# Gates brought home earlier, and a bound on gathers in flight, in the PEER stage of a decoder layer on eight cores

## The chip, the cores and the metric

The kernel runs on all eight cores of one Trainium2 chip. Each core computes the whole layer for its 32 of the 256 tokens, with no exchange between cores. The metric is the device time of the slowest core in microseconds. Three runs of the kernel before took 452.0, 452.16 and 454.03 us; the median is 452.16.

## The reference

Everything up to the last stage is a mixer (sparse attention and a spatial gate) with one output projection. The change touches the last stage only, a retrieval layer over 16384 experts of one neuron each:

```python
def peer(h, w_query, sub_keys, expert_u, expert_v):
    q = jnp.einsum('btd,dq->btq', h, w_query).reshape(b_, t_, PEER_HEADS, 2, PEER_HALF)
    s = jnp.einsum('bthpc,pkc->bthpk', q, sub_keys)
    s1, i1 = lax.top_k(s[..., 0, :], 16); s2, i2 = lax.top_k(s[..., 1, :], 16)
    # the best 16 of the 256 sums s1 + s2, and their ids i1 * 128 + i2
    g = jax.nn.softmax(top_s, axis=-1)
    a = gelu(jnp.einsum('nd,nkd->nk', hx, expert_u[e])) * ge
    return jnp.einsum('nk,nkd->nd', a, expert_v[e])
```

With 8 heads and 16 picks, each token names 128 rows of `expert_u` and 128 rows of `expert_v`, 2048 floats (8 KB) each. A core's 32 tokens name 4096 rows of each.

## The kernel before

**Items, units, gathers.** The 4096 picks of a core are cut into 32 items of 128 (`ITEMS`), 16 in each of two units of four heads (`HALF` is 16). An item has two gathers of 128 rows, one of `peer_u` ("u5" is that of item 5) and one of `peer_v` ("v5"). GpSimd issues all 64 in the order of the list `GATHERS`: u0 to u11, then v0, u12, v1, u13 and so on in turns, and v20 to v31 at the end. A row that another pick of the core already names is fetched once; its other picks are left out of the gather, and their weights are added to the pick that holds the row, its "home". So a v gather can be used only once the weights have been brought home.

**Slots.** A gather lands in one of 16 slots of 1 MB. Slots 0 to 11 are the ring in which the weight tiles stood, 12 and 13 are extra, 14 and 15 are late ones that lie on the id row and its neighbour and come free when both units' `rows_once` are written (`once_ready`). `WIDER_AT` is the number of the gather that takes the first late one, 22 before. Every later gather goes into the slot used longest ago, after its last reader: `rows_turned` for a u, `v_used` for a v. GpSimd issues in order, so one gather that waits holds all behind it.

**TensorE** works through the list `USES`. For a u (`turn_rows`, line 737) it transposes the 128 rows in 16 pieces; ScalarE copies them out (line 1002); with the item before it, TensorE then takes the products with h (`take_dots`, line 747), and one more matmul (line 760) sums them over the four partial rows. For a v (`add_experts`, line 783) it multiplies the rows by `own_weight`, the gates times the gelu, and adds to the output bank. Before, `USES` has u0 to u15, then v0 to v4, then u16, v5, u17, v6 and on in turns.

**Names and homes.** VectorE picks the experts of a unit, TensorE spreads their names over all partitions (`spread_ids`, line 704, four groups of 4), ScalarE copies them to `id_row` (`ids_out`, line 981), and VectorE looks up each pick's home (`find_homes`), writes `rows_once` (line 1368) and, in `share_out` (line 1394), the spread weights of the unit. TensorE brings them home (`bring_home`, line 771, 96 matmuls of 32 columns for each unit), after the items in `HOME_STEPS`: 11 and 14 before. After the second, VectorE copies the two banks (line 1414) and multiplies item by item with the gelu (line 1418).

**Queues.** The weight tiles come through the queue of SyncE and are all in before the gathers have their full rate; the gathers go through the queue of GpSimd (line 1477). There is no planner: the order of each engine is that in which the code is written.

Of the kernel before, what the change touches and what calls it, by code (L numbers as in the profile page):

```python
# [77 lines left out]
HALF = OWN // 2  # L78
ITEMS = UNITS * HALF
SLOTS, EXTRA_SLOTS, LATE_SLOTS = RING, 2, 2  # L80
ALL_SLOTS = SLOTS + EXTRA_SLOTS + LATE_SLOTS
WIDER_AT = HALF + 6
PICKS = ITEMS * P
# [7 lines left out]
GATHERS += [("v", _i) for _i in range(ITEMS - U_ALONE, ITEMS)]  # L91
USES = [("u", _i) for _i in range(HALF)] + [("v", _i) for _i in range(HALF - U_ALONE)] + GATHERS[2 * HALF - U_ALONE:]
WHOLE_ITEMS = 6
IDS_STEP = 3
HOME_STEPS = (11, 14)
DOT_BUFS = 4
# [42 lines left out]
def peer_layer(nc, xT_in, attn_g_in, tiles, peer_u, peer_v, small_in, const_in, pe_in, ffn_rows_in, sg_b, bias_rows,  # L139
               out):  # L140
    with ExitStack() as ctx:
# [255 lines left out]
        def _(pe):  # L397
# [296 lines left out]

            def spread_ids(u):

                pe.wait_ge(picksT_out, u + 1)
                for b in range(4):
                    if u == 1 and b < 3:
# [10 lines left out]
            for u in range(UNITS):  # L710
                for i in range(8):
                    if u == 1 and i == 5:
                        turn_picks(0)
                    if u == 1 and i == 6:
                        spread_ids(0)
                    quarters(AT["query", 8 * u + i], bank[:, QUERY_BANK[u], 0:2 * KEYS],
                             lambda c: hnT[:, c % 4, OWN * (c // 4):OWN * (c // 4 + 1)], 2 * i, 2 * KEYS)
# [45 lines left out]
            def bring_home(u):  # L763
# [4 lines left out]
                for m in range(HALF):  # L768
                    for a in range(2):
                        for part in range(PARTS):  # L770
                            mm = pe.matmul(bank[:, SHARE_BANK[a], ITEMS * m:ITEMS * (m + 1)], at_row[u][:, m],  # L771
                                           spread[u][:, m, 2 * part + a], start=(u == 0 and m == 0 and part == 0),
                                           stop=(u == 1 and part == PARTS - 1), skip_group_check=True)
                if u == 1:
# [13 lines left out]
            for kind, i in USES:  # L788
                if kind == "u":
# [3 lines left out]
                    if i == IDS_STEP:  # L793
                        spread_ids(1)
                    if i >= 1:
                        take_dots(i - 1)
                    if i == IDS_STEP + 1:
                        sum_dots(0, i - 1)
                    if i > IDS_STEP + 1:
                        sum_dots(i - 2, i - 1)  # L800
# [11 lines left out]
        def _(act):  # L812
# [160 lines left out]

            def ids_out(u):

                if u == 1:
                    act.wait_ge(looked_back, 1)
                for k in range(4):
                    act.wait_ge(id_row_spread, 4 * u + k + 1)
# [4 lines left out]
            for u in range(UNITS):  # L984
# [6 lines left out]
                if u == 0:  # L991
                    soften(0)
                    picks_out(0)
                    ids_out(0)

# [23 lines left out]
            for i in range(ITEMS):  # L1019
# [3 lines left out]
                if i == IDS_STEP:  # L1023
                    ids_out(1)
                    soften(1)
                if i >= 1:
                    take_dots_out(i - 1)
                if i == IDS_STEP + 1:
                    activate(0, i - 1)
                if i > IDS_STEP + 1:  # L1030
                    activate(i - 2, i - 1)
# [5 lines left out]
        def _(dve):  # L1037
# [374 lines left out]
            dve.wait_ge(summed_up, 1)  # L1412
            for a in range(2):
                link(dve.tensor_copy(own_weight[:, HALF * a:HALF * (a + 1)].rearrange("p t n -> p (t n)"),
                                     bank[:, SHARE_BANK[a]]))
            for i in range(ITEMS):
# [7 lines left out]
        def _(pool):  # L1424
# [28 lines left out]
            for n, (kind, i) in enumerate(GATHERS):  # L1453
# [12 lines left out]
                else:  # L1466
# [3 lines left out]
                    else:  # L1470
                        pool.wait_ge(v_used, bi + 1)
                if kind == "u" and i < WHOLE_ITEMS:
                    pool.indirect_dma_start(slot[SLOT_OF[n]][:], None, peer_u,  # L1473
# [155 lines left out]
```

## Time and profile before

| | |
|---|---|
| runs, us | 452.0, 452.16, 454.03 |
| profiled execution, slowest core | 450.5 us |
| its span, core 4 | 448.7 us |
| spans of the other cores | 434.8 to 447.5 us |
| TensorE busy | 361.9 us (81%) |
| VectorE, ScalarE, GpSimd busy | 175.1, 175.6, 96.4 us |
| moved by DMA | 142.53 MB, mean 318 GB/s |
| queue of the gathers | 58.07 MB |

The profile is that of the slowest core, core 4, unless another is named. A span goes from a core's first to its last instruction; the time of an execution is a little longer. A matmul of float32 stands as two instructions in the timeline, a transpose as one. "Idle before <- X" names what ended the idle time ahead of a row; "issue" is a wait for nothing that the profile shows. The peer stage begins at about 250 us, where the last weight tiles land, and u0 is turned at 264.7 us.

### The profile page before, as it was taken

What the parts mean: (1) busy time and instruction counts of PE and PEld (TensorE: products, weight loads), DVE (VectorE), ACT (ScalarE), POOL (GpSimd) and SP (SyncE); (2) the same over time, 40 slices, a digit from 0 to 9 for tenths busy, and PEclk for the clock granted to TensorE, in tenths of its full rate; (3) what the DMA queues carried; (4) which work ended last, traced back from release to release, by engine and by line L of the source; (5) the groups of instructions that cost most, each with busy time, mean ns of one, the idle gap of its engine ahead of it and who ended that gap; (6) DMA issues with size and microseconds to landing.
All of it is one profiled execution on the core that took longest, in us unless ns stands there. A gap on an engine that the chain in (4) does not pass through costs nothing.

```text
span 448.7 us, 8769 instructions; the slowest of 8 cores (434.8 to 448.7 us)
## 1 busy us (share of the span) xinstructions
PE 361.9 (81%) x3782; PEld 251.6 (56%) x3782; DVE 175.1 (39%) x359; ACT 175.6 (39%) x325; POOL 96.4 (21%) x91
## 2 busy tenths in 40 slices
PE   0495999979988999885766773899889699999954
PEld 0463787668866784631212351788776367767511
DVE  3973133476677875111007297599002000000000
ACT  3631212157358873000001421887353256555300
POOL 1300000018700000000000525328203544443000
PEclk9998899989999999668656557899899999999979
DMA  7999999999999999999999999999972999999992
GB/s 230 335 334 328 337 343 339 313 332 339 341 336 345 341 339 341 326 343 335 347 343 342 337 329 336 337 337 329 339 271 75 302 337 335 343 335 335 340 293 86
DMA packets 23052, 142.53 MB, mean 318 GB/s; under 512 B 4736, under 2 KB 5393, under 8 KB 6198
## 3 DMA queue, kind: packets, MB, share of 16 engines
q1 hardware_dynamic: 11996, 83.27, 54.5%
q0 software_dynamic: 9216, 58.07, 38.4%
q10 hardware_dynamic: 1802, 0.63, 0.7%
q8 instruction: 30, 0.49, 0.4%
q14 instruction: 8, 0.07, 0.1%
HBM read 150.72 MB, written 0.28 MB: 337 GB/s over the span
## 4 chain that ended last, share of the span: by engine, by line
PE 46%; DMA 40%; issue 5%; DVE 4%; SPq 2%; ACT 2%; POOL 0%; ACTq 0%; POOLq 0%; DVEq 0%
DMA ring<-in_tiles 33%; PE bank L737 13%; PE bank L430 7%; DMA slot<-in_peer_v,rows_once 7%; PE bank L747 7%; PE bank L783 5%; PE bank L760 2%; PE bank L416 2%; PE bank L444 2%; PE bank L417 2%; PE bank L420 2%; DVE ring_lo L1074 1%; PE bank L771 1%; SPq L385 1%; PE bank L647 1%
## 5 line engine op out<-in xcount | busy, mean ns | idle before, releaser
L1002 ACT COPY rowsT<-bank 128x512 f32<-128x512 f32 x128 | 67.1, 608 | 45.2 <-PE bank L737 34.9
L737 PEld LDWEIGHTS bank<-consts,slot 128*128 128x128 f32 x512 | 60.5, 149 | 16.7 <-issue 15.9
L737 PE MATMUL bank<-consts,slot 128*128 128x128 f32 x512 | 67.5, 288 | 2.7 <-issue 2.2
L416 PE MATMUL bank<-h_hi,w_hi 128*128 128x256 f32 x128 | 39.5, 309 | 26.3 <-DVE ring_lo L1074 26.3
L1477 POOL DMA_INDIRECT slot<-in_peer_v,rows_once x32 | 35.8, 1117 | 62.6 <-PE bank L783 42.1
L783 PE MATMUL bank<-slot,own_weight 128*32 128x512 f32 x256 | 39.3, 662 | 8.7 <-DMA slot<-in_peer_v,rows_once 8.0
L416 PEld LDWEIGHTS bank<-h_hi,w_hi 128*128 128x128 f32 x128 | 27.1, 211 | 32.4 <-DVE ring_lo L1074 18.3
L747 PE MATMUL bank<-rowsT,hnT 128*32 128x128 f32 x1024 | 37.7, 277 | 8.3 <-issue 8.0
L830 ACT CAST w_hi<-ring 128x1024 fp32r<-128x1024 f32 x24 | 24.2, 1045 | 50.8 <-DMA ring<-in_tiles 49.4
L444 PE MATMUL bank<-ring,hnT 128*32 128x256 f32 x256 | 28.4, 600 | 14.5 <-DMA ring<-in_tiles 13.7
L417 PE MATMUL bank<-h_lo,w_hi 128*128 128x256 f32 x128 | 38.6, 301 | 0.0
L420 PE MATMUL bank<-h_hi,ring_lo 128*128 128x256 f32 x128 | 38.5, 300 | 0.0
L1418 DVE TENSOR_TENSOR own_weight<-own_weight,acted 128x32 f32<-128x32 f32 x32 | 5.8, 219 | 79.4 <-issue 39.8
L747 PEld LDWEIGHTS bank<-rowsT,hnT 128*32 128x32 f32 x1024 | 27.0, 110 | 16.3 <-issue 13.0
L1477 POOL DMA_INDIRECT slot<-in_peer_u,rows_once x26 | 28.3, 1089 | 29.7 <-DVE rows_once L1368 9.9
L1445 POOL TENSOR_TENSOR ring_lo<-ring,w_hi 128x1024 fp32r<-128x1024 f32 x8 | 19.6, 2465 | 69.4 <-ACT w_hi L830 69.4
L1074 DVE TENSOR_TENSOR ring_lo<-ring,w_hi 128x1024 fp32r<-128x1024 f32 x16 | 18.9, 1220 | 39.5 <-ACT w_hi L830 39.5
L417 PEld LDWEIGHTS bank<-h_lo,w_hi 128*128 128x128 f32 x128 | 27.2, 212 | 0.0
L420 PEld LDWEIGHTS bank<-h_hi,ring_lo 128*128 128x128 f32 x128 | 27.0, 211 | 0.0
L444 PEld LDWEIGHTS bank<-ring,hnT 128*32 128x32 f32 x256 | 9.7, 155 | 30.8 <-DMA ring<-in_tiles 21.4
L1473 POOL DMA_INDIRECT slot<-in_peer_u,rows_of x6 | 5.8, 973 | 84.8 <-DVE rows_of L1324 83.3
L444 PE MATMUL bank<-ring,mixT 128*32 128x512 f32 x128 | 18.3, 716 | 5.6 <-DMA ring<-in_tiles 3.7
(290 smaller groups left out, 518.1 us busy)
## 6 DMA issues: line engine op xcount, KB each, us to landing
ring<-in_tiles SPq DMA_DIRECT2D x76, 1024.0 KB, 29.4
xT<-in_xT SPq DMA_DIRECT2D x4, 512.0 KB, 8.3
small<-in_small SPq DMA_DIRECT2D x1, 922.0 KB, 24.2
bias<-bias_rows ACTq DMA_DIRECT2D x4, 128.0 KB, 14.3
slot<-in_peer_v,rows_once POOLq DMA_INDIRECT x32
slot<-in_peer_u,rows_once POOLq DMA_INDIRECT x26
out<-y_rows SPq DMA_DIRECT2D x1, 256.0 KB, 2.0
consts<-in_const SPq DMA_DIRECT2D x1, 193.0 KB, 14.9
```

What stands on the lines that cost most here:

```text
L416: pe.matmul(dst, hi[:, at], h_hi[:, c], start=(c == 0), stop=False)
L417: mm = pe.matmul(dst, hi[:, at], h_lo[:, c], start=False, stop=False)
L420: mm = pe.matmul(dst, lo[:, at], h_hi[:, c], start=False, stop=(c == DC - 1))
L430: mm = pe.matmul(d, mine[:, c, first + t * P:first + (t + 1) * P], w[:, at], start=(c == 0 and mine is h_hi and w is hi), stop=(c == DC - ...
L444: mm = pe.matmul(dst[OWN * j:OWN * (j + 1)], src(k + c), w[:, at:at + width], start=(k + c == 0), stop=(k + c == DC - 1), skip_group_check ...
L737: mm = pe.transpose(bank[:, b, P * (c % 4):P * (c % 4 + 1)], slot[SLOT_OF[n]][:, P * c:P * (c + 1)], eye)
L747: mm = pe.matmul(bank[at:at + OWN, DOT_BANK, 0:P], hnT[:, c % 4, OWN * (c // 4):OWN * (c // 4 + 1)], rowsT[i % 2][:, c], start=(c < QUARTE ...
L783: mm = pe.matmul(bank[OWN * j:OWN * (j + 1), Y_BANK], own_weight[:, :, i], slot[SLOT_OF[n]][:, 512 * j:512 * (j + 1)], start=(i == 0), sto ...
L830: act.copy(hi_half(k)[:], split_half(k)[0]).then_inc(w_hi_ready, 1)
L1002: act.copy(rowsT[i % 2][:, 4 * b:4 * (b + 1)].rearrange("p c r -> p (c r)"), bank[:, b])\
L1074: dve.tensor_tensor(rest, whole, hi_half(k)[:].bitcast(F32), ALU.subtract).then_inc(w_split, 1)
L1477: pool.indirect_dma_start(slot[SLOT_OF[n]][:], None, peer_u if kind == "u" else peer_v, bass.IndirectOffsetOnAxis(ap=rows_once[:, i:i + 1] ...
```

## The change

The second unit's home comes right after that of the first, behind items 10 and 11. The v's are used in turns from item 12 on (u12, v0, u13, v1, ...). The late slots are taken from gather 18 on in place of 22. Each gather from number 12 on waits until the one three before it has landed. A home is written with 48 matmuls of 64 columns in place of 96 of 32, and VectorE's two copies put the two halves back in order. The names of unit 1 are spread in two pieces, three groups at item 3 and one at item 4; ScalarE copies them behind the rows of item 4, and the first sums (line 760) come an item later.

```diff
-WIDER_AT = HALF + 6
+WIDER_AT = HALF + 2
@@
-USES = [("u", _i) for _i in range(HALF)] + [("v", _i) for _i in range(HALF - U_ALONE)] + GATHERS[2 * HALF - U_ALONE:]
+USES = [("u", _i) for _i in range(U_ALONE)]
+for _i in range(ITEMS - U_ALONE):
+    USES += [("u", U_ALONE + _i), ("v", _i)]
+USES += [("v", _i) for _i in range(ITEMS - U_ALONE, ITEMS)]
+AHEAD, AHEAD_FROM = 3, 12
-HOME_STEPS = (11, 14)
+HOME_STEPS = (10, 11)
@@ bring_home
                 for m in range(HALF):
-                    for a in range(2):
-                        for part in range(PARTS):
-                            mm = pe.matmul(bank[:, SHARE_BANK[a], ITEMS * m:ITEMS * (m + 1)], at_row[u][:, m],
-                                           spread[u][:, m, 2 * part + a], start=(u == 0 and m == 0 and part == 0),
-                                           stop=(u == 1 and part == PARTS - 1), skip_group_check=True)
+                    for part in range(PARTS):
+                        mm = pe.matmul(bank[:, SHARE_BANK[m // BATCH], 2 * ITEMS * (m % BATCH):2 * ITEMS * (m % BATCH + 1)],
+                                       at_row[u][:, m], spread[u][:, m, 2 * part:2 * part + 2].rearrange("p a n -> p (a n)"),
+                                       start=(u == 0 and m % BATCH == 0 and part == 0), stop=(u == 1 and part == PARTS - 1),
+                                       skip_group_check=True)
@@ TensorE's loop over USES, kind "u"
                     if i == IDS_STEP:
-                        spread_ids(1)
+                        spread_ids(1, 0, 3)
                     if i >= 1:
                         take_dots(i - 1)
                     if i == IDS_STEP + 1:
+                        spread_ids(1, 3, 4)
+                    if i == IDS_STEP + 2:
                         sum_dots(0, i - 1)
-                    if i > IDS_STEP + 1:
+                    if i > IDS_STEP + 2:
                         sum_dots(i - 2, i - 1)
@@ ScalarE's loop over the items
                 rows_out(i)
                 if i == IDS_STEP:
-                    ids_out(1)
                     soften(1)
+                if i == IDS_STEP + 1:
+                    ids_out(1, 0, 3)
                 if i >= 1:
                     take_dots_out(i - 1)
                 if i == IDS_STEP + 1:
+                    ids_out(1, 3, 4)
+                if i == IDS_STEP + 2:
                     activate(0, i - 1)
@@ VectorE, after summed_up
-            for a in range(2):
-                link(dve.tensor_copy(own_weight[:, HALF * a:HALF * (a + 1)].rearrange("p t n -> p (t n)"),
-                                     bank[:, SHARE_BANK[a]]))
+            by_token = own_weight[:].rearrange("p (a m) n -> p m a n", a=2)
+            for b in range(2):
+                link(dve.tensor_copy(by_token[:, BATCH * b:BATCH * (b + 1)],
+                                     bank[:, SHARE_BANK[b]].rearrange("p (m a n) -> p m a n", m=BATCH, a=2)))
@@ GpSimd's loop over GATHERS
+                if n >= AHEAD_FROM:
+                    m = n - AHEAD
+                    pool.wait_ge(rows_in[SLOT_OF[m]], 16 * TURN[m])
```

On TensorE, from the transposes of item 14 to the first v's. The number behind `slot` is that of the slot, `spread1` holds the weights of unit 1; slot12 holds v0 and slot0 v1. Before:

```order
L737 MATMUL bank<-consts_94,slot3_83 128x128 x16
L747 MATMUL bank<-rowsT1_76,hnT_125 32x128 x16
L760 MATMUL bank<-consts_94,dots0_178 128x32
L771 MATMUL bank<-spread1_189,at_row1_186 128x32 x96
L737 MATMUL bank<-consts_94,slot5_85 128x128 x16
L747 MATMUL bank<-rowsT0_75,hnT_125 32x128 x16
L760 MATMUL bank<-consts_94,dots1_179 128x32
L783 MATMUL bank<-slot12_119,own_weight_98 32x512 x4
L783 MATMUL bank<-slot0_80,own_weight_98 32x512 x4
```

The changed kernel on TensorE, from the first home (behind item 10) to v1:

```order
L774 MATMUL bank<-spread0_188,at_row0_185 128x64 x48
L741 MATMUL bank<-consts_94,slot11_91 128x128 x16
L751 MATMUL bank<-rowsT0_75,hnT_125 32x128 x16
L764 MATMUL bank<-consts_94,dots1_179 128x32
L774 MATMUL bank<-spread1_189,at_row1_186 128x64 x48
L741 MATMUL bank<-consts_94,slot13_120 128x128 x16
L751 MATMUL bank<-rowsT1_76,hnT_125 32x128 x16
L764 MATMUL bank<-consts_94,dots2_180 128x32
L787 MATMUL bank<-slot12_119,own_weight_98 32x512 x4
L741 MATMUL bank<-consts_94,slot1_81 128x128 x16
L751 MATMUL bank<-rowsT0_75,hnT_125 32x128 x16
L764 MATMUL bank<-consts_94,dots3_181 128x32
```

v0 moved from behind item 15 to behind item 12 (slot 13), and both homes stand ahead of it, each half as many matmuls.

On ScalarE, from the rows of item 3 to those of item 4, with the semaphores that each waits for. Before:

```order
L1002 COPY rowsT_76<-bank 128x512 [waits rows_turned,dotted]
L1002 COPY rowsT_76<-bank 128x512 [waits rows_turned] x3
L981 COPY id_row<-bank 128x4x8x16 [waits id_row_spread,looked_back]
L981 COPY id_row<-bank 128x4x8x16 [waits id_row_spread] x3
L967 ACTIVATE soft<-soft 128x16 [waits soft_shifted]
L1010 COPY dots_180<-bank 128x128 [waits dotted]
L1002 COPY rowsT_75<-bank 128x512 [waits rows_turned,dotted]
```

The changed kernel on ScalarE, the same place:

```order
L1008 COPY rowsT_76<-bank 128x512 [waits rows_turned,dotted]
L1008 COPY rowsT_76<-bank 128x512 [waits rows_turned] x3
L973 ACTIVATE soft<-soft 128x16 [waits soft_shifted]
L1016 COPY dots_180<-bank 128x128 [waits dotted]
L1008 COPY rowsT_75<-bank 128x512 [waits rows_turned,dotted]
L1008 COPY rowsT_75<-bank 128x512 [waits rows_turned] x3
L987 COPY id_row<-bank 128x4x8x16 [waits id_row_spread,looked_back]
L987 COPY id_row<-bank 128x4x8x16 [waits id_row_spread] x2
L1016 COPY dots_181<-bank 128x128 [waits dotted]
L987 COPY id_row<-bank 128x4x8x16 [waits id_row_spread,looked_back]
```

The four copies of the id row moved behind the four copies of item 4's rows, the last of them behind one more copy of dots.

On GpSimd, the gathers 26 to 30 with what each waits for (`rows_in` with a slot's number: the landing in that slot). Before:

```order
L1477 DMA slot10_90<-in_peer_v,rows_once_191 128x2048 [waits rows_turned]
L1477 DMA slot11_91<-in_peer_u,rows_once_191 128x2048 [waits rows_turned]
L1477 DMA slot12_119<-in_peer_v,rows_once_191 128x2048 [waits v_used]
L1477 DMA slot13_120<-in_peer_u,rows_once_191 128x2048 [waits rows_turned]
L1477 DMA slot0_80<-in_peer_v,rows_once_191 128x2048 [waits v_used]
```

The changed kernel on GpSimd:

```order
L1490 DMA slot10_90<-in_peer_v,rows_once_191 128x2048 [waits rows_in7,rows_turned]
L1490 DMA slot11_91<-in_peer_u,rows_once_191 128x2048 [waits rows_in8,rows_turned]
L1490 DMA slot12_119<-in_peer_v,rows_once_191 128x2048 [waits rows_in9,v_used]
L1490 DMA slot13_120<-in_peer_u,rows_once_191 128x2048 [waits rows_in10,rows_turned]
L1490 DMA slot0_80<-in_peer_v,rows_once_191 128x2048 [waits rows_in11,v_used]
```

The gathers keep their order and, here, their slots; each has one wait more, for the landing of the gather three before it.

## Rows read from the trace of the kernel before

**Rows 1.** The page, 40 equal slices of the span: rate of the DMA.

```profile
GB/s 230 335 334 328 337 343 339 313 332 339 341 336 345 341 339 341 326 343 335 347 343 342 337 329 336 337 337 329 339 271 75 302 337 335 343 335 335 340 293 86
```

**Rows 2.** Stretches: us, engines' busy us, granted clock, DMA share, GB/s.

```profile
330.00:340.00 10.00, 7.77 (x181) 7.16 (x183) 2.16 (x9) 4.28 (x11) 0.00 (x0) 1.00 0.44 154
340.00:350.00 10.00, 8.73 (x111) 5.13 (x103) 1.09 (x9) 3.07 (x7) 5.73 (x6) 1.00 0.50 153
350.00:360.00 10.00, 7.25 (x64) 4.01 (x66) 0.21 (x1) 2.31 (x6) 5.56 (x7) 1.00 0.95 295
```

**Rows 3.** Timeline of GpSimd: start, us, line, tiles, idle before and what ended it.

```profile
303.44 3.35 POOL L1477 DMA_INDIRECT slot<-in_peer_u,rows_once  x1 [2.20 <-PE bank L737]
...
317.19 0.99 POOL L1477 DMA_INDIRECT slot<-in_peer_u,rows_once  x1 [0.30 <-issue]
342.75 0.99 POOL L1477 DMA_INDIRECT slot<-in_peer_v,rows_once  x1 [24.56 <-PE bank L783]
```

**Rows 4.** Timeline of TensorE, items 3, 11 and 12, homes, v's and the tail.

```profile
289.44 0.39 PE L704 MATMUL bank<-picksT,name_of 32*128 32x128 bf16 x4 [1.04 <-ACT id_row L981]
...
313.51 1.94 PE L737 MATMUL bank<-consts,slot 128*128 128x128 f32 x16
...
316.63 0.23 PE L771 MATMUL bank<-spread,at_row 128*128 128x32 bf16 x3
...
319.58 2.35 PE L771 MATMUL bank<-spread,at_row 128*128 128x32 bf16 x88 [0.66 <-issue]
...
340.81 4.56 PE L783 MATMUL bank<-slot,own_weight 128*32 128x512 f32 x40
...
368.54 1.12 PE L783 MATMUL bank<-slot,own_weight 128*32 128x512 f32 x8
...
372.84 1.12 PE L783 MATMUL bank<-slot,own_weight 128*32 128x512 f32 x8
...
431.77 2.03 PE L783 MATMUL bank<-slot,own_weight 128*32 128x512 f32 x8 [2.03 <-DMA slot<-in_peer_v,rows_once]
434.15 1.96 PE L783 MATMUL bank<-slot,own_weight 128*32 128x512 f32 x8 [0.34 <-DMA slot<-in_peer_v,rows_once]
```

**Rows 5.** Timeline of VectorE: find_homes of unit 1, its spread, the copies.

```profile
292.10 0.09 DVE L1352 MATCH_VALUE_LOAD found<-row_id,id_row 128x8 f32 x1 [5.66 <-ACT id_row L981]
...
310.08 3.36 DVE L1394 TENSOR_TENSOR spread<-at_item,share 128x3072 bf16<-128x3072 bf16 x1
337.77 1.42 DVE L1414 COPY own_weight<-bank 128x512 f32<-128x512 f32 x2 [24.34 <-PE bank L771]
```

**Rows 6.** TensorE's waits from 262 to 449: us in total, times, longest.

```profile
PE bank L783 <- DMA slot<-in_peer_v,rows_once: 8.0, 8, 2.4
PE bank L771 <- issue: 4.3, 5, 2.2
```

**Rows 7.** Stretches of 2 us, columns as in rows 2.

```profile
342.00:344.00 2.00, 2.00 (x24) 0.88 (x20) 0.00 (x0) 0.00 (x0) 0.99 (x1) 1.00 0.04 8
344.00:346.00 2.00, 2.00 (x22) 0.98 (x15) 0.00 (x0) 0.00 (x0) 1.65 (x2) 1.00 0.34 86
...
432.00:434.00 2.00, 1.80 (x8) 0.07 (x3) 0.00 (x0) 0.00 (x0) 0.00 (x0) 0.50 0.94 270
...
440.00:442.00 2.00, 1.00 (x8) 0.29 (x8) 0.00 (x0) 0.00 (x0) 0.00 (x0) 1.00 0.15 61
```

**Rows 8.** The chain that ended last, its end: start, us, what.

```profile
411.06 33.17 DMA slot<-in_peer_v,rows_once
444.37 1.16 PE bank L783 x6
```

**Rows 9.** Spans of the cores, that of core 7.

```profile
core 7: 447.5 us, clock 0.897
```

**Rows 10.** Stretches on core 2, then on core 3, columns as in rows 2.

```profile
335.00:345.00 10.00, 10.00 (x108) 6.24 (x110) 1.95 (x15) 3.39 (x9) 3.85 (x4) 0.85 0.32 110
...
335.00:345.00 10.00, 10.00 (x131) 7.48 (x128) 0.44 (x2) 5.52 (x14) 7.92 (x8) 1.00 0.99 400
```

More of the change, by code:

```diff
@@ L693, in turn_picks, with spread_ids @@
                   .then_inc(picks_turned, 1)
-            def spread_ids(u):
+            def spread_ids(u, first, end):
                 pe.wait_ge(picksT_out, u + 1)
-                for b in range(4):
+                for b in range(first, end):
                     if u == 1 and b < 3:
@@ L714, in _ @@
                     if u == 1 and i == 6:
-                        spread_ids(0)
+                        spread_ids(0, 0, 4)
                     quarters(AT["query", 8 * u + i], bank[:, QUERY_BANK[u], 0:2 * KEYS],
@@ L972, in picks_out, with ids_out @@
                 act.copy(picksT[:, u], bank[0:2 * TOPK, PICK_BANK, 0:P]).then_inc(picksT_out, 1)
-            def ids_out(u):
+            def ids_out(u, first, end):
                 if u == 1:
                     act.wait_ge(looked_back, 1)
-                for k in range(4):
+                for k in range(first, end):
                     act.wait_ge(id_row_spread, 4 * u + k + 1)
@@ L993, in _ @@
                     picks_out(0)
-                    ids_out(0)
+                    ids_out(0, 0, 4)
             def rows_out(i):
@@ L1028, in _ @@
                 if i == IDS_STEP + 1:
+                    ids_out(1, 3, 4)
+                if i == IDS_STEP + 2:
                     activate(0, i - 1)
-                if i > IDS_STEP + 1:
+                if i > IDS_STEP + 2:
                     activate(i - 2, i - 1)
```

## The prediction

> **What bounds the kernel now.** I read the slices first, then the stretches of ten microseconds behind the 29th, then what GpSimd issues, what TensorE does, and last how the final gathers land. The rate of the DMA engines is level at 313 to 347 GB/s from the second slice to the 29th and again from the 33rd to the 38th, with a hole of 271, 75 and 302 in the slices 30 to 32 [rows 1]. So nearly the whole program goes at the pace of memory, apart from the hole and the last two slices. In stretches, 330 to 340 us carry 154 GB/s, 340 to 350 carry 153 and 350 to 360 carry 295 [rows 2]. Against a level of 338 (the middle of the slices on both sides) that is 5.4 + 5.5 + 1.3 = 12.2 us of transfer time lost.
>
> The hole comes from a slot that is not free. GpSimd issues gather 27 at 317.19 and then sits 24.56 us until a matmul of line 783 lets it go at 342.75 [rows 3]. That is gather 28 (v8), which goes into the slot of v0, and v0 is first multiplied at 340.81, behind the second home of the gates and item 15 [rows 4]. The 28 gathers already issued run out between 330 and 340.
>
> The end hangs on the DMA again: the last gather is issued at 411.06 and lands 33.17 us later in the chain [rows 8], so at that point a deep queue stands before the engines; TensorE waits 8.0 us, 8 times, for such landings [rows 6]. After the last of them 1.16 us of matmul, the addition and the store follow [rows 8]: last landing 444.4, end of span 448.7.
>
> **The change, part by part.** The sum is against the profiled execution: 450.5 us with a span of 448.7, so 1.8 us lie around it. The median of the runs is 452.16, another 1.7 above; I add both at the end.
>
> *1. v0 is used 17 us earlier.* Item 11 ends at 316.6 on TensorE [rows 4]. Now both homes follow within an item of each other, ahead of item 12, with 48 matmuls each of twice the width instead of 96. Before, 88 of them took 2.35 us, 27 ns each; at 27 to 53 ns (no cost for the width, or all of it) 48 take 1.3 to 2.6 us. I take 1.3, since the row's 27 ns for 32 columns looks like a cost per matmul and not per column. The start of item 12 is then 316.6 + 2.6 = 319.2 (321.7 with the other bound), it takes 3.1 (items follow each other at that distance: 313.5 to 316.6), and v0's multiplication 1.1: slot 12 is free at about 323.5, at latest 326, where it was 342. The hole opened only after 330, so gather 28 comes before the engines run dry, also with its 2.5 us from issue to first bytes (0.04 busy in 342 to 344, 0.34 in 344 to 346, [rows 7]). After that TensorE frees two slots in 4.30 us (from one v to the next, 368.54 to 372.84, [rows 4]), while the DMA needs 4.8 or more for two gathers (part 4); so slots are no longer short and the hole of 12.2 us goes. Were only half the hole filled, 6.1 would remain; that is the low bound of this term.
>
> *2. Is the second home ready?* It needs the spread tile of unit 1, written from 310.08 to 313.4 [rows 5]. That chain on VectorE starts at 292.10, when ScalarE has copied the id rows. ScalarE now copies them one item later (behind the rows of item 4), so I shift the whole chain by one item, 3.1 us: rows_once of unit 1 at 302, the second spread at 316.6. TensorE reaches the second home at 317.9. The margin is 1.3 us; each us beyond it is a us on TensorE. Behind it VectorE copies the sums in 1.4 us (337.77, [rows 5]), under item 12's 3.1 us. I cost the copy and the interleaving at nothing. The two late slots, which now come at gathers 18 and 19, wait for the same rows_once at 302; the gathers ahead of them have not yet landed then, so nothing runs dry. The 1.04 us that TensorE waited for the id row [rows 4] goes, since the fourth group of names now stands an item later.
>
> *3. TensorE's own work.* It becomes the second limit. Its last matmul ends at 445.5; take out the 8.0 us of waits and 2.3 for three multiplications at half clock in the tail (2.03 and 1.96 us for the first two, 1.12 at full clock, [rows 4]; granted clock 0.50 in 432 to 434, [rows 7]; 2.3 is these two and a shorter third), and TensorE alone would end at 435.2. The homes lose 96 matmuls at 25 ns, 2.4 us, and the name wait 1.0: 431.8. This keeps all its stalls on "issue", of which 4.3 us stand within the two homes [rows 6]; with shorter homes some of them may go.
>
> *4. At most three in flight.* From gather 12 on, each is issued only when the third before it has landed. Two stay queued, about 4.8 us of work (431.77 and 434.15, where TensorE goes on after a landing, are 2.4 apart, [rows 4]), and a refill takes about 2.5 us from its issue, or 3.3 us with the landing seen first. So the slowest engine never runs dry; an engine that is more than about 1.5 us ahead of it does. Engines are that far apart today: in the tail the busy share falls over twelve microseconds, and is still 0.15 at 440 to 442 [rows 7]. From below, the cost is negative: engines that idle leave their share of memory to those that lag, as core 3 shows, which moved 400 GB/s in the ten microseconds in which core 2, with 110, had its own hole [rows 10]. The tail's unevenness is then gone too, worth up to 5 us (430 to 444 at 338 instead of what the stretches carry). From above: if the starved engines' time is simply lost, 0.2 us for each of 52 gathers is 10 us. I take zero, by the row of core 3, and keep -5 and +10 for the range. GpSimd has one more weak point: a gather issued while VectorE writes a spread takes 3.35 us instead of 1.0 (303.44, [rows 3]); such a gather comes 2.4 us late, twice, still inside the 4.8.
>
> The Trainium skill speaks against this part. "DMA: Bandwidth & Descriptors", section "Anatomy of one DMA — SWDGE (gpsimd) path", gives every DMA about 2 us that do not depend on its size, and its rules for authors say to issue early and wait late so that this cost is covered; here the issue is held back. By that rule each of the 52 gathers would have up to 2 us in the open unless two others cover it. The trace's 2.5 us from issue to first bytes agrees with the size of that cost, and whether two queued gathers cover it no run here shows yet. The same page (section "Bandwidth") says that two cores of one memory share its rate; the 400 beside 110 agrees.
>
> *The sum.* DMA: last landing 444.4 - 12.2 = 432.2, then 1.1 of matmul: 433.3. TensorE alone: 431.8. The later one holds: 433.3, and 3.2 to the end of the span: 436.5. Core 7, now at 447.5 [rows 9], has such a hole as well and I take it to get to about 436 likewise. 436.5 + 1.8 = 438.3 for a profiled execution, 440.0 against the median shown.
>
> **Rivals.**
> *A. The lag of the slow engines stays, or TensorE stalls take over.* The engines that end last started their hole late: for them less than 12.2 us was idle. If they don't speed up, they gain about 8; likewise if two or three us of waiting for the second home and fresh issue stalls come onto TensorE's 431.8. For it: the falling shares of the tail [rows 7] and the margin of only 1.3 us. Against it: core 3's 400 GB/s. Time: 452.2 - 8 = 444.
>
> *B. The cap evens the engines out.* The tail's 5 us go too, and the DMA would end at 427; then TensorE binds, at 431.8 less some issue stalls, say 430.5. End of span 433.7, 437 against the median. For it: rows 10. Against it: TensorE's stalls have no reason to go.
>
> *C. The cap starves the engines (slower).* Its place is the DMA queue from gather 12 on; its price is the time in which the engines ahead have nothing, per gather, and it decides from 12.2 / 52 = 0.23 us per gather on. At 0.3 it costs 15.6, time 455.5. For it: 2.5 us from issue to first bytes and a spread of the engines of several us, against only 4.8 us queued. Against it: rates of 338 are below what the same engines move beside an idle neighbour, 400, so 15% of their time can be lost without loss of rate.
>
> *D. The gates don't get home sooner.* If the spread of unit 1 comes so late that v0 is used only at 335 or after, the hole stays and only the 2 to 3 us of TensorE's work change, which the DMA hides: 451. For it only the shift of the id rows; it would need 12 us of shift, and I see 3.
>
> **How the numbers follow.** Forecast 440.0 with 0.60, A 0.17, B 0.13, C 0.06, D 0.04. A measurement of this kernel tells about 0.5%, 2.3 us, from no change. Forecast, A and B are faster, 0.90; D is the same, and C in its mildest form too: 0.05; slower 0.05. The range goes from 435 (B with issue stalls gone as well) to 446 (A with 6 us gained of the hole), which leaves out C, D and little else.
>
> **What would show it.** Right: no slice below 320 GB/s in the slices 30 to 32; GpSimd never idle for more than 4 us; the first matmuls of the v product at 322 to 325, after a single item since the second home; each home 1.3 us plus stalls; the busy share of DMA 0.9 or more with the rate still near 338; the last gather landing within about 8 us of its issue. Wrong: a new hole near 303 to 317 (late slots or GpSimd held), a wait of TensorE for the spread, a rate under 320 GB/s from 340 on with TensorE waiting for landings throughout (C), or the last v used well behind 434 with a level rate (A).

## The result, and the profile after

The changed kernel takes 456.05 us (median of six runs, 455.74 to 457.6), the kernel before in the same comparison 452.3 us (six runs, 451.52 to 454.03). The ratio is 1.0086, with a 95% interval of 1.0061 to 1.0112: slower by 0.9%, or 3.9 us. In some executions one die takes longer at a lower granted clock; such executions enter no ratio here. 440.0 was forecast, in a range of 435 to 446. The time is close to that of rival C (455.5), which had a chance of 0.06.

The profiled execution took 455.99 us, with a span of 454.2 us on core 5. From its page, the DMA's busy share and rate in the 40 slices (answers to [rows 1]), and the time from issue to landing of the two kinds of gathers:

```profile
DMA  8999999999999999999999999897999998999894
GB/s 194 326 332 331 339 339 336 316 318 336 326 331 346 348 336 346 324 345 331 337 346 336 349 325 336 307 279 241 292 305 318 307 312 307 308 307 297 271 302 141
...
slot<-in_peer_v,rows_once POOLq DMA_INDIRECT x32, 7.8
slot<-in_peer_u,rows_once POOLq DMA_INDIRECT x26, 18.1
```

The hole of 271, 75, 302 is gone. In its place the rate is lower everywhere from the 26th slice on, where the first bounded gathers are issued (about 290 us): mostly 297 to 318, where [rows 1] has 329 to 343 outside the hole and ahead of the last two slices. A deep hole has been traded for a shallow loss over 150 us. The loss is deepest at its start, 279, 241 and 292 in the slices 27 to 29 (295 to 329 us). All eight cores dip there, to between 269 and 314 GB/s in 290 to 330. On core 5 two issues of GpSimd are long in this stretch, while VectorE writes the spread tiles:

```profile
305.48 3.42 POOL L1490 DMA_INDIRECT slot<-in_peer_u,rows_once  x1 [3.20 <-PE bank L741]
...
312.68 3.69 POOL L1490 DMA_INDIRECT slot<-in_peer_u,rows_once  x1 [1.58 <-DMA slot<-in_peer_v,rows_once]
```

The same in stretches; us, busy us of TensorE, its weight loads, VectorE, ScalarE and GpSimd, granted clock, share of the DMA, GB/s. Core 5 of the changed kernel:

```profile
290.00:310.00 20.00, 19.48 (x266) 17.10 (x262) 15.16 (x30) 16.92 (x35) 9.20 (x7) 0.81 0.92 276
310.00:330.00 20.00, 20.00 (x332) 17.20 (x328) 8.23 (x21) 10.70 (x25) 8.74 (x6) 0.81 0.85 268
330.00:350.00 20.00, 20.00 (x254) 14.16 (x246) 1.01 (x5) 10.65 (x26) 6.96 (x8) 0.89 0.95 316
350.00:420.00 70.00, 63.55 (x832) 45.52 (x828) 3.12 (x15) 35.04 (x84) 24.18 (x25) 0.98 0.94 305
```

The long level stretch of the kernel before, core 4:

```profile
350.00:420.00 70.00, 67.25 (x872) 47.42 (x872) 3.27 (x15) 36.32 (x91) 29.86 (x31) 1.00 0.99 331
```

305 GB/s at a share of 0.94 stand against 331 at 0.99. Core 5 also shows a granted clock of 0.81 in its first two stretches. That isn't what makes the kernel slow: core 7 of the same execution, with a span of 452.6 us, has the full clock there, 273 in place of 276 GB/s in the first stretch and the same 305 in the long one (298 against 268 in the second):

```profile
290.00:310.00 20.00, 19.11 (x300) 16.78 (x295) 15.39 (x30) 18.19 (x40) 8.77 (x7) 1.00 0.88 273
310.00:330.00 20.00, 19.50 (x350) 15.86 (x346) 8.34 (x22) 10.69 (x26) 6.92 (x7) 1.00 0.94 298
...
350.00:420.00 70.00, 57.96 (x746) 41.86 (x738) 2.81 (x13) 31.60 (x76) 24.40 (x25) 0.95 0.93 305
```

The first half of the change does what it says. TensorE's timeline on core 5 (start, us, line, tiles, count), the answer to [rows 4]:

```profile
314.99 1.74 PE L774 MATMUL bank<-spread,at_row 128*128 128x64 bf16 x48
...
320.27 1.75 PE L774 MATMUL bank<-spread,at_row 128*128 128x64 bf16 x48
...
325.65 1.32 PE L787 MATMUL bank<-slot,own_weight 128*32 128x512 f32 x8
```

Both homes stand within one item, neither waits for its spread, and v0 is used at 325.65 instead of 340.81.

How GpSimd issues now (the answer to [rows 3]):

```profile
341.71 0.99 POOL L1490 DMA_INDIRECT slot<-in_peer_v,rows_once  x1 [2.00 <-DMA slot<-in_peer_u,rows_once]
344.86 0.99 POOL L1490 DMA_INDIRECT slot<-in_peer_u,rows_once  x1 [2.17 <-DMA slot<-in_peer_v,rows_once]
347.80 0.99 POOL L1490 DMA_INDIRECT slot<-in_peer_v,rows_once  x1 [1.95 <-DMA slot<-in_peer_u,rows_once]
```

Each of these issues ends a wait for a landing, not for a slot. The waits of TensorE (us in total, times, longest; the answer to [rows 6]):

```profile
PE bank L787 <- DMA slot<-in_peer_v,rows_once: 11.2, 10, 3.1
PE bank L741 <- DMA slot<-in_peer_u,rows_once: 6.4, 5, 1.7
```

8.0 us have become 17.6, and now the u's are waited for as well. The chain that ended last says it most plainly (start, us, what). Where [rows 8] has one landing of 33.17 us out of a deep queue, the chain is now a loop of landing, issue, landing:

```profile
408.22 6.67 DMA slot<-in_peer_u,rows_once
...
415.73 7.08 DMA slot<-in_peer_v,rows_once
...
423.98 7.92 DMA slot<-in_peer_v,rows_once
...
432.74 7.54 DMA slot<-in_peer_v,rows_once
...
441.12 7.73 DMA slot<-in_peer_v,rows_once
448.84 0.14 issue
448.98 2.01 PE bank L787 x6
```

Each turn of the loop is 7.5 to 8.8 us: a landing of 6.7 to 7.9 and, but for the last, 0.84 to 1.17 us until the next issue. A turn carries three gathers. From 408.22 to 448.84 there are five turns, so 2.71 us for a gather. The loop, and nothing on an engine, sets the pace at the end. The first bounded gather, v0, is issued at 290.34:

```profile
290.34 0.99 POOL L1490 DMA_INDIRECT slot<-in_peer_v,rows_once  x1 [14.21 <-DMA slot<-in_peer_u,rows_once]
```

From there to the last issue at 441.12 there are 51 gathers, 2.96 us each.

### The profile page after: what moved, and what is told of

The parts are those of the page before. It is cut to its first block, busy times and chain, and to the rows that moved or that the text cites. A ratio compares the mean times of both kernels' runs of the same rounds, so it can differ in the third digit from the quotient of the medians.

```text
span 454.2 us, 8628 instructions; the slowest of 8 cores (443.0 to 454.2 us)
## 1 busy us (share of the span) xinstructions
PE 367.6 (81%) x3686; PEld 255.5 (56%) x3686; DVE 178.6 (39%) x359; ACT 177.8 (39%) x324; POOL 95.4 (21%) x91
## 4 chain that ended last, share of the span: by engine, by line
DMA 50%; PE 41%; issue 3%; SPq 2%; ACT 2%; DVE 1%; POOLq 0%; ACTq 0%; DVEq 0%
DMA ring<-in_tiles 33%; PE bank L741 11%; DMA slot<-in_peer_v,rows_once 10%; PE bank L434 7%; DMA slot<-in_peer_u,rows_once 7%; PE bank L751 5%; PE bank L787 2%; PE bank L568 2%; PE bank L420 2%; PE bank L448 1%; PE bank L421 1%; PE bank L424 1%; PE bank L764 1%; SPq L389 1%; PE bank L651 1%
## 5 line engine op out<-in xcount | busy, mean ns | idle before, releaser
L741 PEld LDWEIGHTS bank<-consts,slot 128*128 128x128 f32 x512 | 64.8, 156 | 23.8 <-DMA slot<-in_peer_u,rows_once 13.1
L741 PE MATMUL bank<-consts,slot 128*128 128x128 f32 x512 | 72.1, 302 | 6.9 <-DMA slot<-in_peer_u,rows_once 6.4
L787 PE MATMUL bank<-slot,own_weight 128*32 128x512 f32 x256 | 42.0, 733 | 11.2 <-DMA slot<-in_peer_v,rows_once 11.2
L1490 POOL DMA_INDIRECT slot<-in_peer_v,rows_once x32 | 32.6, 1019 | 69.3 <-DMA slot<-in_peer_u,rows_once 39.5
L1490 POOL DMA_INDIRECT slot<-in_peer_u,rows_once x26 | 30.8, 1186 | 52.4 <-PE bank L741 19.5
L448 PE MATMUL bank<-ring,hnT 128*32 128x256 f32 x256 | 26.9, 569 | 17.9 <-DMA ring<-in_tiles 16.5
L751 PE MATMUL bank<-rowsT,hnT 128*32 128x128 f32 x1024 | 39.3, 292 | 2.3 <-issue 2.3
L751 PEld LDWEIGHTS bank<-rowsT,hnT 128*32 128x32 f32 x1024 | 28.8, 116 | 9.9 <-issue 7.0
L787 PEld LDWEIGHTS bank<-slot,own_weight 128*32 128x32 f32 x256 | 9.0, 179 | 25.0 <-issue 23.7
## 6 DMA issues: line engine op xcount, KB each, us to landing
slot<-in_peer_u,rows_once POOLq DMA_INDIRECT x26, 18.1
```

Source lines behind the costliest of these rows:

```text
L448: mm = pe.matmul(dst[OWN * j:OWN * (j + 1)], src(k + c), w[:, at:at + width], start=(k + c == 0), stop=(k + c == DC - 1), skip_group_check ...
L741: mm = pe.transpose(bank[:, b, P * (c % 4):P * (c % 4 + 1)], slot[SLOT_OF[n]][:, P * c:P * (c + 1)], eye)
L751: mm = pe.matmul(bank[at:at + OWN, DOT_BANK, 0:P], hnT[:, c % 4, OWN * (c // 4):OWN * (c // 4 + 1)], rowsT[i % 2][:, c], start=(c < QUARTE ...
L787: mm = pe.matmul(bank[OWN * j:OWN * (j + 1), Y_BANK], own_weight[:, :, i], slot[SLOT_OF[n]][:, 512 * j:512 * (j + 1)], start=(i == 0), sto ...
L1490: pool.indirect_dma_start(slot[SLOT_OF[n]][:], None, peer_u if kind == "u" else peer_v, bass.IndirectOffsetOnAxis(ap=rows_once[:, i:i + 1] ...
```

## The experiments

The theory after the result: the order of use brings the gain, the bound of three takes more than that away, because the way from a gather's issue over its landing to the next issue is longer than the transfer of three. Rivals: the gain never came (the lag of the slow DMA engines), or the homes and the late slots cost something near 300 us. The runs were compared with the kernel before in several groups, in which it took 450.3 to 452.3 us; so runs of different groups are set against each other by their ratios, and a difference of ratios is given in us of a kernel of 452.3.

**Without the bound.** The changed kernel, all else left:

```diff
-                if n >= AHEAD_FROM:
-                    m = n - AHEAD
-                    pool.wait_ge(rows_in[SLOT_OF[m]], 16 * TURN[m])
```

> The changed kernel without the bound on gathers in flight. Theory S (the bound starves the engines): the stretches from 290 to 430 us go back from some 305 GB/s to about 338, no hole appears at slices 30 to 32, and the time is 440 (436 to 446), clearly faster than before. Rival M (the rate falls by itself once all cores gather without a pause, as u and v rows in turns are harder on the memory): the rate stays near 305 to 315 and the time near 452 to 456. Rival P (the later id rows, the late slots or TensorE's order cost the time): 450 or more with a rate that dips at 300 to 320.

Measured: 442.38 us (before 450.54 in the same comparison), ratio 0.9827, interval 0.9763 to 0.9891. Its slices, its last stretches and the end of its chain, core 6:

```profile
GB/s 194 317 338 323 342 343 334 328 320 326 342 351 338 342 339 342 324 338 346 338 342 348 336 345 333 340 340 310 345 330 342 332 335 343 342 319 307 346 262 49
```

```profile
350.00:420.00 70.00, 68.61 (x888) 46.86 (x888) 3.68 (x17) 34.99 (x89) 25.76 (x26) 1.00 0.99 332
420.00:430.00 10.00, 6.85 (x36) 1.48 (x40) 0.00 (x0) 0.00 (x0) 0.00 (x0) 0.71 0.63 236
430.00:440.00 10.00, 4.51 (x32) 0.88 (x24) 0.69 (x1) 0.00 (x0) 0.00 (x0) 0.84 0.13 51
```

```profile
406.79 29.07 DMA slot<-in_peer_v,rows_once
435.85 0.14 issue
435.99 1.16 PE bank L786 x7
```

No hole, no shallow loss, and the deep queue is back. The last landing is at 435.9, against 444.4 in [rows 8]: 8.5 us sooner, not 12.2. The engines still end far apart, as a share of 0.63 and then 0.13 shows. So the bound costs 1.0086 less 0.9827, 2.6% or 11.7 us, and the rest of the change gives 1.7%, 7.8 us.

**The bound alone.** The kernel before, with the three lines added and nothing else:

> The kernel before with nothing but the bound: from gather 12 on each waits for the landing of the one three before it. Theory S: the hole stays, since v0 is used as late as before, and the stretches around it fall to about 305 GB/s; 52 gathers at 0.25 us more each give up to 13 us, but what is late before the hole is partly absorbed by it (the gathers up to 27 have about 12 us of room), so 458 to 464. Rivals M and P: the bound is harmless, the time is 451 to 454.

Measured: 453.02 us, ratio 1.0073, interval 1.0047 to 1.0099. Core 0:

```profile
GB/s 227 324 328 331 339 342 338 312 329 335 344 341 340 342 341 335 326 352 338 341 351 340 341 327 337 298 272 305 308 306 309 301 303 298 303 287 297 295 303 143
```

The expectation missed: I had added the price of the bound to a hole that stays. But there is no hole in this row. The bound slows the gathers ahead of it so much that the slot of v0 is free by the time it is needed: on this core v0 is first used at 329.31, and gather 28 is issued at 337.44, after a wait for a landing.

```profile
337.44 1.01 POOL L1481 DMA_INDIRECT slot<-in_peer_v,rows_once  x1 [2.13 <-DMA slot<-in_peer_u,rows_once]
```

One loss swallows the other. The rate of 298 to 309 is the same as in the changed kernel, so the shallow loss belongs to the bound, whatever the order of use. Nor does the order of use show in the time once the bound is there: 1.0073 without it, 1.0086 with it.

**The order of use alone.** The kernel before with the v's used in turns and the homes behind items 10 and 11; narrow homes, names and late slots as before:

```diff
-USES = [("u", _i) for _i in range(HALF)] + [("v", _i) for _i in range(HALF - U_ALONE)] + GATHERS[2 * HALF - U_ALONE:]
+USES = [("u", _i) for _i in range(U_ALONE)]
+for _i in range(ITEMS - U_ALONE):
+    USES += [("u", U_ALONE + _i), ("v", _i)]
+USES += [("v", _i) for _i in range(ITEMS - U_ALONE, ITEMS)]
-HOME_STEPS = (11, 14)
+HOME_STEPS = (10, 11)
```

> The kernel before with only the order of use and the home steps changed (homes behind items 10 and 11, v's in turns from item 12), without the bound, with homes of 96 matmuls, the id rows and the late slots as before. If this order alone fills the hole: 442 to 444 (0.982 to 0.986 of before), rate 330 or more in slices 30 to 32. If the narrower homes or the later id rows also matter to the end: 445 or more.

Measured: 442.57 us, ratio 0.9829, interval 0.9785 to 0.9873. That is the whole of the 1.7%: with this order, the wider homes, the later names and the earlier late slots give nothing beyond the intervals, which are 2 to 3 us wide to either side. The rate was expected at 330 or more in the slices 30 to 32, and that missed: on core 5 a dent is left of the hole.

```profile
GB/s 228 331 321 326 345 335 333 321 320 329 340 346 338 343 335 343 335 337 337 346 335 346 323 338 313 348 340 334 340 338 294 315 335 341 334 344 343 313 276 68
```

**The rest alone.** The changed kernel without the bound, with the old uses and homes behind items 11 and 14:

> The changed kernel without the bound and with the old order of use and home steps (11 and 14): what is left of the change are the homes of 48 matmuls, the id rows an item later and the late slots from gather 18. If only the order of use matters, the hole is back and the time is that of the kernel before, ratio 0.995 to 1.003. If my term for TensorE's own work (3 us) were on the path, 0.990 to 0.995.

Measured: 445.62 us (median of six). Only two of the six, 446.40 and 445.72, can be set against the kernel before, which took 449.5 (median of six such executions): a ratio of 0.992, 3.4 us, without an interval and so only an indication. It lies in the range that was expected if TensorE's own work were on the path, not in that of no change; but what the trace shows is an earlier v0. The stretch of the hole on cores 2 and 7 (to be read beside [rows 2, 10]):

```profile
335.00:345.00 10.00, 7.99 (x111) 5.43 (x110) 0.43 (x2) 4.22 (x12) 5.41 (x7) 1.00 0.99 334
```

```profile
335.00:345.00 10.00, 9.49 (x124) 5.88 (x122) 2.24 (x15) 3.17 (x8) 4.95 (x5) 1.00 0.46 152
```

On core 2 the hole is gone, since TensorE gets to v0 at 319.15, where the kernel before has 338.30 on this core:

```profile
319.15 4.56 PE L783 MATMUL bank<-slot,own_weight 128*32 128x512 f32 x40
```

On core 7 half of it is left. So v0 comes forward without any change in the order of the v's. The shorter homes and the names save 3 to 4 us by the prediction's own sum, less than the 19 us of core 2; which of these two and the late slots does it was not separated. The two parts of the change seem to fill the same hole, and their gains don't add.

**How many in flight.** The changed kernel with another bound, `AHEAD = 6`, `4`, `2` and `1` in place of 3:

> The changed kernel with at most six gathers in flight in place of three. Theory S: twice the queue covers the refill and the spread of the engines, the rate is 330 to 338 GB/s and the time 440 to 444, within 1% of the kernel without the bound. Rivals M and P: the same as the changed kernel, 452 to 457.

> The changed kernel with at most four in flight. Loop theory: a gather under the bound lands about 7.8 us after its issue and the next is issued some 0.8 us after the landing, so three in flight carry a gather each 2.8 us; with four the loop would need 10.6 us (four times the 2.65 us of the free rate), more than it takes, so the bound is slack on average and only an engine far ahead runs dry: rate 320 to 333 GB/s, time 443 to 447. If the engines' spread decides instead (the last engine is 8 to 17 us behind the first without a bound), four gathers still cost half of what three do: 448 to 450.

> The changed kernel with at most two in flight. Loop theory: the time from issue to landing falls a little, to 6 to 7 us, and the loop of two takes 7 to 8 us: 3.5 to 4 us for a gather, 52 of them 45 to 65 us longer than with three, 500 to 520. If the bound of three costs through the engines' spread alone, two costs about 1.5 times as much: 463.

> The changed kernel with one gather in flight: this measures a gather by itself, from issue to the last landing, with nothing queued before it. By the part that I used in the forecast (2.5 us to first bytes and 2.4 of transfer) it would be 5 us and the time about 570; if a lone gather takes 6 to 7 us, with 0.8 to the next issue, the 52 gathers take 350 to 400 us and the time is 650 to 700.

| in flight | us | before, us | ratio | issue to landing of v, u, us |
|---|---|---|---|---|
| 1 | 629.78 (one execution) | 450.27 | 1.40 | 5.4, 5.4 |
| 2 | 487.18 (one execution) | 450.27 | 1.08 | 6.1, 6.8 |
| 3 | 456.05 | 452.3 | 1.0086 [1.0061, 1.0112] | 7.8, – |
| 4 | 441.27 | 450.27 | 0.9818 [0.9789, 0.9847] | 9.9, 10.4 |
| 6 | 442.02 | 450.54 | 0.9822 [0.9774, 0.9870] | not shown |
| no bound | 442.38 | 450.54 | 0.9827 [0.9763, 0.9891] | not shown |

For the u's with three in flight the page has 18.1, which is not a time under the bound: in the chain above such a landing takes 6.67. The expectation for six held. The others had the order right and the sizes wrong: four is faster than 443 to 447, two is faster than 500 to 520, and one lies between the two times that were named. The time from issue to landing isn't a constant of the loop, it grows with the number in flight.

The stretch of 350 to 420 us with four, two and one in flight, on the slowest core of each:

```profile
350.00:420.00 70.00, 55.84 (x718) 37.54 (x722) 2.84 (x13) 28.35 (x69) 25.70 (x26) 0.98 0.99 333
420.00:430.00 10.00, 6.91 (x40) 1.19 (x32) 0.00 (x0) 0.00 (x0) 2.97 (x3) 0.81 0.97 315
```

```profile
350.00:420.00 70.00, 48.81 (x565) 36.43 (x564) 2.21 (x10) 25.33 (x58) 18.79 (x19) 0.88 0.74 244
```

```profile
350.00:420.00 70.00, 37.22 (x341) 28.27 (x339) 1.30 (x6) 16.27 (x35) 10.87 (x11) 0.73 0.44 151
```

Divide the rate by the share: 343 GB/s per full share with one in flight, 330 with two, 324 with three, 336 with four, 335 without a bound. The share is what falls, and the rate falls with it: in none of the five is an engine's idle time made up by the others. The shares are rounded, so the differences between 324 and 336 say little.

With one in flight the loop can be read by itself, GpSimd on core 7:

```profile
361.75 0.99 POOL L1490 DMA_INDIRECT slot<-in_peer_v,rows_once  x1 [5.16 <-DMA slot<-in_peer_u,rows_once]
368.06 0.99 POOL L1490 DMA_INDIRECT slot<-in_peer_u,rows_once  x1 [5.33 <-DMA slot<-in_peer_v,rows_once]
374.15 0.99 POOL L1490 DMA_INDIRECT slot<-in_peer_v,rows_once  x1 [5.09 <-DMA slot<-in_peer_u,rows_once]
```

A turn is 6.1 to 6.3 us with the engines busy for 44% of it, 2.7 us. So about 3.5 us of every turn are outside the transfer. The Trainium skill, "DMA: Bandwidth & Descriptors", section "Anatomy of one DMA — SWDGE (gpsimd) path", puts a DMA at 2.0 us and its bytes at 436 GB/s; for 0.92 MB (58.71 MB of the gathers' queue over 64 gathers) that would be an estimate of 4.1 us. The run with a single gather in flight shows 5.4; the measurement decides.

The first bounded issue with four in flight, core 3, and its chain:

```profile
286.04 0.98 POOL L1490 DMA_INDIRECT slot<-in_peer_v,rows_once  x1 [13.25 <-DMA slot<-in_peer_u,rows_once]
...
404.23 9.28 DMA slot<-in_peer_v,rows_once
...
414.35 10.12 DMA slot<-in_peer_v,rows_once
...
425.30 8.35 DMA slot<-in_peer_v,rows_once
433.65 0.14 issue
433.79 1.93 PE bank L787 x8
```

It is still a loop, with 0.84 us from a landing to the next issue, but 29.4 us now carry twelve gathers: 2.45 us for each instead of 2.71. From the first bounded issue to the last, 286.04 to 425.30, it is 2.73 us for each of 51 gathers instead of 2.96. The difference, 0.23 us, makes 11.5 us over 51 gathers, about the price of the bound of three. The longer landing time goes with engines that are busy throughout (share 0.99), and it costs nothing.

**Where the bound costs.** The changed kernel with the bound only from gather 28 on (`AHEAD_FROM = 28`), and only for gathers 12 to 27 (`if AHEAD_FROM <= n < 28`):

> The changed kernel, with the bound of three only from gather 28 on, where the gathers of the second unit set in and the engines once had the hole. Theory S with its cost spread evenly over the gathers: 36 of 52 gathers are still bound, so 36/52 of the loss against the kernel without the bound stays, some 450 to 452. If the cost lies in the first 16 gathers (VectorE holding GpSimd up, waits at 300 to 320 us), the time is 442 to 446.

> The changed kernel with the bound of three on gathers 12 to 27 alone. The bound from 28 on cost about 8 us and both together about 12; if the costs add up, the first 16 gathers cost 4 to 6 us: 446 to 448. If late gathers in this stretch are made up behind it (slots free, the DMA with a backlog to take), it costs under 2: 442 to 444.

Measured: from 28 on 450.34 us, ratio 1.0002 [0.9968, 1.0037]; for 12 to 27 447.77 us, ratio 0.9960 [0.9914, 1.0007]. Against the 0.9827 without a bound these are 1.8% (8 us for 36 gathers, 0.22 each) and 1.3% (6 us for 16 gathers, 0.38 each). Together 14 us, against 11.7 for the whole bound, which the intervals allow. The stretches of 350 to 420, first of the kernel bounded from 28 on (core 3), then of the one bounded only up to 27 (core 7):

```profile
350.00:420.00 70.00, 52.57 (x700) 36.68 (x698) 2.89 (x13) 28.35 (x69) 24.63 (x25) 1.00 0.95 307
```

```profile
350.00:420.00 70.00, 65.17 (x831) 45.35 (x831) 3.26 (x15) 34.54 (x87) 26.33 (x27) 0.92 0.99 334
```

The rate follows the bound: 307 with it, 334 as soon as it ends. So the price is paid gather by gather, not once near the homes. That the first 16 seem to cost more each agrees with the dip at 295 to 329 us in the changed kernel. The intervals are too wide to be sure of it, and what makes the dip was not separated: the queue that runs down when the bound sets in, the long issues of GpSimd, or fuller gathers.

**Order of use and a bound of four**, on the kernel before:

> The kernel before with the order of use and the home steps changed and at most four gathers in flight from gather 12 on; homes, id rows and late slots as before. By the pieces so far: 440.5 to 443, ratio 0.978 to 0.985, no different from the same without a bound beyond 1 us. If the bound of four evens the engines out at the end, the time is 1 to 2 us under it.

Measured: 441.18 us, ratio 0.9840, interval 0.9763 to 0.9917. It can't be told from the changed kernel with four in flight (441.27). Either beats both kernels, by 1.6 to 1.8% against before. That the bound of four adds anything to the order alone (0.9829) is not shown.

## Why the prediction was wrong

The step that failed is part 4, "At most three in flight", which took the price of the bound as zero by the row of core 3. It is 11.7 us, above even the 10 us named as the upper end. Without it the changed kernel comes to 0.9827 of the kernel before, 444.5 us in the comparison of the forecast: inside the range, but 4.5 above the 440.0 and at the 444 of rival A. So the gain from the hole was put too high as well, by about a third.

- *Part 1, the hole goes:* right in the mechanism, too large in size. v0 is used at 325.65 on core 5 (322 to 325 was the sign), no slice near 330 to 350 falls to a hole, and GpSimd's waits between gathers no longer exceed 4 us there. The slices 30 to 32 still miss the sign of 320 GB/s (305, 318, 307), by the bound's shallow loss. The homes take 1.74 and 1.75 us at a granted clock of 0.81, nearer to the 1.3 that was taken than to 2.6. But filling the hole gives 8.5 us at the last landing, not 12.2. That is the size of rival A (engines that started their hole late gain about 8), and the shares of 0.63 and 0.13 at the end of the unbounded kernel fit it; that this is the cause was not tested.
- *Part 2, the second home is ready:* right, no wait for the spread.
- *Part 3, TensorE is the second limit:* not reached in the changed kernel, where TensorE waits 17.6 us for the DMA. Nor do the 2.4 us saved in the homes show once the order is changed, the order alone being as fast. That the homes, the names and the late slots may count when the order is not changed (0.992) I had not seen.
- *Part 4, the first number:* 4.8 us of queued work against a refill of 3.3 us "so the slowest engine never runs dry". This compared only the start of a refill. The bound waits for a whole landing, so what must fit is the turn, from one issue to the issue three gathers later: 7.8 us from issue to landing (the median) and 0.84 or more to the next issue, 8.9 on average from the first bounded issue to the last (three times 2.96). Three gathers need 8.2 us at the pace of the run with four. It doesn't fit by 0.7 us a turn, 0.23 a gather. Over 51 gathers that is 11.5 us; 11.7 were measured. The slow issues on GpSimd, "still inside the 4.8" by the prediction, stand where the rate is lowest, 241 GB/s; a new hole near 303 to 317 was one of its signs of being wrong. That they cause it is not shown.
- *Part 4, the second number:* that 15% of the engines' time can be lost without loss of rate, from 400 GB/s on core 3. This was a wrong transfer. Core 3 moved 400 with all its engines busy (share 0.99) while a neighbour stood still for a long stretch [rows 10]. In the changed kernel the engines idle 6% in place of 1%, and the rate falls by 8%, 331 to 305: nothing is handed on. I had the sum of both ends, -5 and +10, and chose a middle by the row that flattered the change; the row nearest to a thin queue was the 2.5 us from issue to first bytes [rows 7], and it spoke against it. By the Trainium skill's rule to issue early and wait late ("DMA: Bandwidth & Descriptors", "Rules for kernel authors") up to 2 us were in the open for each gather; the runs show 0.23 of them uncovered with three in flight, and with four nothing that a time shows.
- *Rival B:* the bound does even the engines out. With four in flight the share is 0.97 in 420 to 430 where it was 0.63 without a bound. It brought no 5 us: 0.9818 against 0.9827, within the intervals. Either the uneven tail was not lost time that a bound gives back, or four in flight lose elsewhere what they gain there; the runs don't tell these apart.
- *Rival C:* right in mechanism and place, and held for unlikely. Its sign, a rate under 320 GB/s from 340 on with TensorE waiting for landings, is what the trace shows. The price is 0.23 us a gather, its point of decision and not its 0.3; that its time of 455.5 is nearly met is luck, since the bound costs 3.9 us less than its 15.6 and the rest of the change gives about 4.5 us less than forecast.
- *Chances:* the two numbers of part 4 had no row behind them, and no run of this kernel had a shallow queue. The ends named for the bound, -5 and +10, lay 15 us apart, more than the gain of 12.2; a chance of 0.05 for slower was too little.

Left open: why core 3 moved 400 GB/s beside a neighbour with a share of 0.32 [rows 10], while with one in flight, where the share is 0.44, the rate per full share is only 343; and what makes the dip at 295 to 329 us. That waiting for part of a landing instead of the whole would shorten the turn wasn't tried.

## What to carry to other kernels

A bound on transfers in flight is a loop: issue, landing, next issue. Divide the length of a turn by the number in flight (here 8.9 by 3, 2.96 us), and compare it with the pace at which the engines are busy throughout (here 2.73); the length is measured best with the bound in place, since the time from issue to landing in a deep queue (33 us here) says nothing of it. With one in flight it is the latency alone, here 6.2 us for a gather that keeps the engines busy for 2.7. Their ratio is 2.3, but the landing time grows as more are in flight, so three were not enough and four were: in this kernel one more than the ratio rounded up. And where two edits open the same gap, time each alone: here the order of use alone has the whole gain, and the bound of three had only a price.

## What was not expected of the hardware

- The knee is sharp: 1.40, 1.08, 1.009 and 0.982 of the kernel before with one to four gathers in flight, then flat. Between three and four lie 2.7%, 12 us.
- A gather alone takes 5.4 us from issue to landing while its bytes occupy the engines for about 2.7.
- In the level stretch a DMA engine's idle time is simply lost: 324 to 343 GB/s per full share with one to four in flight and without a bound, with all eight cores bounded alike. The 400 GB/s of [rows 10] was moved while a neighbour had a hole of its own.
